# Moving four row stores and the decode scalars of an mLSTM stage in a two-layer decoder step

### Which function is being tuned?

```python
q = einsum('bthd,hde->bthe', xh, w_q)            # 4 heads of 256
k = einsum('bthd,hde->bthe', xh, w_k) / 16
v = einsum('bthd,hde->bthe', uh, w_v)
gates = concat([q, k, v]) @ w_if + b_if          # li, lf = log_sigmoid
# per chunk of 128 tokens (prompt) or per token (samples), carry C, n, m:
num = (q k^T * exp(dmat - m_row)) v + dec * C q
den = sum(sc) + dec * n q
h   = num / max(|den|, exp(-m_row))
C'  = dc * C + sum_s ws v k ;  n' = dc * n + sum_s ws k
...
z = rmsnorm(x) @ w_in_a                          # among others the columns o_pre ("o0_0", "o0_1")
```

### What does the change do?

The last four squares of the last burst are stored by SyncE directly behind the others, ahead of the loads of the `o0` weights, and a wait for them ahead of the sample gates' store is dropped. The six parts of the samples' scalars on VectorE become three, at n = 6, 10 and 11 of the recurrence's loop and not before it and at n = 2 to 6; ScalarE's exponential for them moves from n = 1 to n = 8, and SyncE's stores of them and its first three pair loads from n = 14 to n = 19.

```diff
@@ stage1_sp
             load_qkv(sp, 3, range(3))
-            for n in squares_of_burst(3)[:-4]:
+            for n in squares_of_burst(3):
                 store_squares(sp, n)
@@ stage2_sp
-                if n == 14:
+                if n == 19:
                     pair_scalars_sp(sp)
                     sp.wait_ge(sig("states_saved").sem, 128)
                     for i in range(3):
                         pair_load(sp, i)
@@ stage2_act
-                if n == 1:
+                if n == 8:
                     pair_scalars_act(act)
@@ stage2_dve
             dve.wait_ge(step.sem, step.n)
-            pair_scalars_dve(dve, 0)
             dve.wait_ge(sig("conv_saved").sem, 48)
@@ stage2_dve
-                    if 2 <= n <= 6:
-                        pair_scalars_dve(dve, n - 1)
+                    if n in (6, 10, 11):
+                        pair_scalars_dve(dve, (6, 10, 11).index(n))
@@ gates_sp
             for name in ("o0_0", "o0_1"):
                 load_item(sp, name)
-            for n in squares_of_burst(3)[-4:]:
-                store_squares(sp, n)
             sp.wait_ge(sig("sample_gates_ready").sem, 2)
-            for n in range(len(SQUARES) - 4, len(SQUARES)):
-                sp.wait_ge(*square_stored(n))
@@ pair_scalars_dve
-            elif part == 2:
                 do(nc.vector.scalar_tensor_tensor(out=col(12), in0=col(11), scalar=-1.0, in1=col(7), op0=ALU.mult,
                                                   op1=ALU.max))
                 do(nc.vector.tensor_tensor(col(12), col(11), col(12), ALU.max))
-            elif part == 3:
+            else:
                 do(nc.vector.reciprocal(col(12), col(12)))
                 nc.vector.tensor_tensor(col(13), col(5), col(12), ALU.mult)
                 nc.vector.tensor_tensor(col(14), col(10), col(12), ALU.mult)
                 nc.vector.tensor_copy(col(15), col(5))
-            elif part == 4:
                 do(nc.vector.tensor_scalar(WK32, k, col(6), None, ALU.mult))
-            else:
                 nc.vector.scalar_tensor_tensor(out=NN32, in0=SN, scalar=col(5), in1=WK32,
                                                op0=ALU.mult, op1=ALU.add).then_inc(sig("pair_scalars").up(), 1)
```

### What does the profiler show before the change?

The page is one execution under the profiler, slowest core; times in us unless marked ns, Lnnn a source line. Parts: engine busy times, 40 slices in busy tenths (PEclk is TensorE's granted clock), DMA queues, the critical chain, the costliest instruction groups (busy, mean ns, idle before and its releaser), DMA issues.

```text
span 1714.8 us, 22688 instructions
## 1 busy us (share of the span) xinstructions
PE 1694.7 (99%) x8122; PEld 1295.7 (76%) x8122; DVE 966.3 (56%) x1924; ACT 588.2 (34%) x1441; POOL 520.1 (30%) x551
## 2 busy tenths in 40 slices
PE   9999999999999999999999999999999999999998
PEld 5577765878888888744458888888888888889643
DVE  1455554786666656474662653366436644566775
ACT  1421234554565234352321123331243134533312
POOL 0152200633322002152003552246414643122640
PEclk9999999999999999999999999999999999999999
DMA  8413654856755234451121342236233673845333
GB/s 278 141 63 92 133 109 80 258 172 156 225 176 171 92 93 140 160 186 49 60 100 50 65 126 75 75 98 170 85 98 106 177 211 120 292 148 165 123 111 112
DMA packets 306543, 229.02 MB, mean 134 GB/s; under 512 B 165120, under 2 KB 263456, under 8 KB 306039
## 3 DMA queue, kind: packets, MB, share of 16 engines
q1 hardware_dynamic: 220024, 197.66, 37.8%
q10 hardware_dynamic: 86406, 29.91, 6.8%
HBM read 178.46 MB, written 55.94 MB: 137 GB/s over the span
## 4 chain that ended last, share of the span: by engine, by line
PE 91%; DVE 3%; issue 3%; POOL 2%; ACT 1%; ACTq 0%; DVEq 0%; POOLq 0%
PE PS L3863 51%; PE PS L2680 13%; PE PS L625 4%; PE PS L2216 3%; PE PS L309 3%; PE PS L414 3%; PE PS L2254 2%; PE PS L2227 2%; PE PS L2251 2%; PE PS L1024 1%; PE PS L1017 1%; PE PS L637 1%; DVE WK L788 1%; POOL RING L1303 0%; PE PS L2781 0%
## 5 line engine op out<-in xcount | busy, mean ns | idle before, releaser
L3863 PE MATMUL PS<-HT,RING 128*128 128x258 f32 (+2 forms) x1776 | 443.7, 382 | 1.3 <-issue 1.2
L3863 PEld LDWEIGHTS PS<-HT,RING 128*128 128x128 f32 x1776 | 329.3, 190 | 49.9 <-issue 5.7
L3941 ACT ACTIVATE BIG<-PS 128x256 f32<-128x256 f32 (+2 forms) x140 | 53.7, 383 | 410.0 <-PE PS L3863 405.6
L3863 PE MATMUL PS<-BIG,RING 128*128 128x258 f32 (+1 forms) x656 | 159.1, 381 | 0.0
L3863 PEld LDWEIGHTS PS<-BIG,RING 128*128 128x128 f32 x656 | 123.3, 190 | 18.1 <-issue 0.2
L3863 PE MATMUL PS<-BIG,WK 128*128 128x258 f32 (+1 forms) x448 | 113.5, 384 | 0.9 <-DVE BIG L3327 0.9
L3863 PE MATMUL PS<-HT,CST 128*128 128x256 f32 (+2 forms) x432 | 109.9, 382 | 0.1
L2680 PE MATMUL PS<-BIG 128*128 128x512 f32 x232 | 106.6, 597 | 0.5 <-DVE BIG L4046 0.5
L3863 PEld LDWEIGHTS PS<-BIG,WK 128*128 128x128 f32 x448 | 82.6, 190 | 15.8 <-issue 4.3
L3863 PEld LDWEIGHTS PS<-HT,CST 128*128 128x128 f32 x432 | 79.8, 190 | 11.6 <-DVE BIG L4040 0.9
L625 PE MATMUL PS<-WK,RING 128*128 128x344 f32 x288 | 84.1, 452 | 0.0
(11 more groups left out here) (497 smaller groups left out, 3208.1 us busy)
## 6 DMA issues: line engine op xcount, KB each, us to landing
RING<-in_w_in_a SPq DMA_DIRECT2D x14, 1024.0 KB, 6.4
WK<-in_cache_mem_kv SPq DMA_DIRECT2D x56, 256.0 KB, 5.7
RING<-in_w_kv_b SPq DMA_DIRECT2D x12, 1024.0 KB, 5.3
RING<-in_w_in_b SPq DMA_DIRECT2D x12, 1024.0 KB, 5.5
WK<-in_cache_win SPq DMA_DIRECT2D x40, 256.0 KB, 5.1
window_key_value_rows<-WK ACTq DMA_DIRECT2D x148, 64.0 KB, 2.2
RING<-in_w_mkv SPq DMA_DIRECT2D x16, 512.0 KB, 4.9
BIG<-in_x_prompt SPq DMA_DIRECT2D x16, 512.0 KB, 3.2
```

The costliest lines, as they stand in the source:

```text
L3863: last = nc.tensor.matmul(PS[:, bank, 0:mid - lo], weight_block(u // 2, s, k), h_block(layer_of(u), u % 2, t, k), start=(k == 0 and j not ...
L3941: nc.scalar.activation(part(u, n2 if j == 0 else n1, lo, mid), PS[:, banks(u)[0], 0:mid - lo], ACT.Copy).then_inc(sig("projections_copied" ...
```

### How fast was the old version?

| | |
|---|---|
| time, median of 3 runs | 1718.13 us (1716.74 to 1718.23) |
| profiled execution: its own time, its span | 1716.74 us, 1714.8 us |
| TensorE busy (of the span) | 1694.7 us (99%) |
| VectorE busy | 966.3 us (56%) |
| ScalarE busy | 588.2 us (34%) |
| GpSimd busy | 520.1 us (30%) |
| granted TensorE clock, mean | 0.999 |
| chain that ended last: TensorE, VectorE, issue, GpSimd | 91%, 3%, 3%, 2% |

### What did the forecast say?

TensorE was taken to bound both places touched; 12.5 (weights) + 7 (pair product) + 1.5 (inserts) = +21 us, less a little for overlap, gave 1738 us, range 1728 to 1746.

### What happened to the run time?

The edit cost 1.6% of the run time.

The changed kernel took 1746.15 us (median of 4 runs, 1744.46 to 1747.39) against 1718.18 us: 28.0 us more, ratio 1.0158 with a 95% interval of 1.0140 to 1.0177. That is 8 us above the predicted 1738 us and 0.15 us above the upper end of the range, 1746 us. Its profiled execution took 1745.21 us, with a span of 1743.4 us.

The account below looks back on a forecast made before the run.

Parts of the forecast that it names:

- Weights behind the stores: End of stage 1: `o0` weight loads move from 264.48 to about 277.7, land at 282.3; TensorE stands about 12.5 us.
- TensorE runs without a gap up to the recurrence: Before the recurrence: TensorE was taken to run without a gap up to 302 us.
- The pair product late for ScalarE: Recurrence: GpSimd's pair 0 product, behind chunk 5's broadcast and mask, comes at 357; ScalarE wants it before 347.99; TensorE loses about 7 us.
- The inserted parts: VectorE in the recurrence: three inserts of 1 to 1.8 us cost about 2.5 us, old ones about 1: +1.5 us.
- The earlier stores free nothing: End of stage 1: storing the last squares earlier frees nothing that anyone waits for; no gain.
- overlap: Whole kernel: a little taken off the +21 us sum, giving 1738 us.

### Why was the prediction right, and where a step was mis-sized?

The forecast was slower by 20 us (1738 us, range 1728 to 1746); measured were 28 us (1746.15 us), so the direction and the places were right and the size was at the range's upper end, 0.15 us beyond it. The main cause is two independent losses on TensorE, one at the end of stage 1, where it waits for weights that SyncE issues behind sixteen stores, and one in the recurrence, where it waits for inserted VectorE work and for a late product of GpSimd. Each was worth about 12 us when its half of the change ran alone (+11.9 and +11.3 us).

- **Weights behind the stores: about 12.5 us forecast, 12.5 measured, in part by luck.** The forecast was that SyncE, having sixteen stores to issue first, would reach the `o0` weight loads 13 us late, that they land 4.6 us later, and that nothing hides the wait, as the gates product sits inside that projection. SyncE issued them at 278.48 instead of 264.48, and TensorE waited 10.69 us. The wait came out shorter than forecast since TensorE arrived 2.3 us later, for reasons ahead of the change. What the sum left out filled it up: after the wait TensorE's granted clock was 0.50, its lower level of 1.2 GHz, and six products took 3.69 us where they had taken 2.00. With the stores moved and the scalars left alone, the wait was 10.44 us and the recurrence took 99.0 us instead of 99.3. The forecast also said that TensorE runs without a gap up to the recurrence; the kernel before has two waits there, of 1.5 and 0.3 us early in stage 1, which bear on nothing here.

- **The pair product late for ScalarE: 7 us forecast, 7.3 measured, the mechanism right, the price in part by luck.** The forecast chain was: the scalars ready later, so the pair loads go out ahead of chunk 5's row broadcast; GpSimd masks in program order, so the pair product waits for that broadcast; ScalarE, also in order, waits for the product; TensorE loses 7 us. Measured: ScalarE waited 6.75 us and TensorE 5.45, so the wait was over-estimated; with the lower clock behind it, which the forecast left out, that unit of the recurrence (one head of one chunk) took 7.3 us more (10.29 instead of 2.95). The chain began some 6 us later into the recurrence than forecast, as the inserts had held TensorE up, but ScalarE came some 7 us later too. Issuing that one broadcast ahead of the pair loads let ScalarE go without waiting, brought the unit back to 2.95 us and shortened the recurrence from 112.7 to 108.1 us. There the first pair's loads went out 1.9 us earlier and its product was made 9.2 us earlier, so it is the order of the broadcast and the six loads in one queue that makes this share, and not late loads as such.

- **The inserted parts: mis-sized, 1 to 1.8 us each forecast, 4.3, 2.5 and 1.3 us measured.** This is the step that failed. The forecast put their net cost at 1.5 us, 2.5 for the new inserts less 1 for the old. TensorE lost 5.6 us in the two units around the first part and 2.5 us in those around the second, and regained 0.8 us where the old ones had been: 7.3 us net. The sizes fit the durations that the operations of the first two parts had at their old places, where GpSimd was idle. In their new place these ran while GpSimd summed operands in SBUF: a one-column addition took 0.45 to 0.76 us instead of 0.15, the first part 4.3 us instead of 1.4, and TensorE waited 4.03 us behind the first and 2.26 behind the second. With GpSimd's sums moved away and VectorE's program untouched, the first part took 1.3 us, TensorE's wait fell to 0.67 us, the two units around it took 4.9 us less, and the recurrence as a whole 5.5 us less. The third part ran just after GpSimd had finished and was as quick as forecast. The Trainium skill, "SBUF — State Buffer", section "Who interferes with whom", states that a VectorE instruction with two SBUF inputs contends with a GpSimd instruction that reads SBUF; its section "Summary: rules for kernel authors" adds that the second one to issue fully blocks until the first finishes. The traces agree: with the sums moved behind the next mask, an addition that began 0.11 us behind GpSimd's mask took 1.17 us and ended 0.01 us behind it, while in the changed kernel the 32x1 and 128x1 operations with one SBUF input or a PSUM input kept their 0.14 to 0.16 us beside GpSimd's work.

- **The clock: left out.** Three waits of TensorE, of 10.69, 4.03 and 5.45 us, were each followed by a stretch at a lower granted clock: 0.50 in the 4 us from 282, 0.66 in the 5 us from 340, 0.64 in the 8 us from 376. By the products' longer durations that cost 1.7, 1.8 and 1.9 us, 5.4 us in all; it is contained in the 12.5, 5.6 and 7.3 us above. A wait of 2.26 us in the same kernel was not followed by a drop. The Trainium skill, "TensorE: Matmul & The Clock Gate", section "What's actually happening", gives the same two levels, 1.2 GHz when idle and 2.4 GHz when busy; the 0.50 measured right behind the longest wait is its lower one.

- **"The earlier stores free nothing": right.** With the stores moved alone, the recurrence behind them became no shorter beyond 0.3 us: 99.0 us instead of 99.3.

In numbers, between the two traces: 2.3 us ahead of the change (not explained, in unchanged code; six kernels with the same TensorE program up to there differ by up to 2.2 us), 12.5 at the end of stage 1, 13.4 in the recurrence, 0.5 behind it. Of the recurrence's 13.4 us, 9.7 are TensorE's longer waits (15.9 us in total against 6.2) and 3.7 the lower clock behind two of them. The traces differ by 28.6 us and the forecast was 20. The 8.6 us between them are 5.8 in the inserts, 2.3 ahead of the change, 1 that the forecast took off for overlap, 0.5 behind the recurrence and 0.3 in the pair product, less 1.3 in the units behind it.

Open: the two halves alone add to 23 us and the whole change to 28, with overlapping intervals. A kernel with the broadcast and GpSimd's sums both moved was not tried.

### What carries over to other kernels?

Before moving a DMA forward in a queue, look at what stands behind it: here sixteen stores took SyncE 11.5 us to issue and pushed back by that much the weight loads behind them, which started 14.0 us later in all. Price an operation with the trace of the place where it will run, not of the place it leaves: look at what the neighbour engine does to the same memory in that stretch. And when a long wait of TensorE is forecast, add what the clock takes behind it: here 1.7 to 1.9 us behind waits of 10.69, 4.03 and 5.45 us, and some 3 us behind one of 10.44 us in the kernel with the stores moved alone.

### What did the runs show of the hardware?

- VectorE's two-input operations on SBUF lengthened from 0.15 to as much as 1.17 us beside GpSimd's tensor operations, ending with GpSimd's own end within 0.01 us in two cases read off (333.61 beside 333.60, 334.71 beside 334.70). One larger operation with one SBUF input lengthened too: a multiplication of 32x256 took 0.52 us while GpSimd worked, in the kernel before, and 0.33 us with GpSimd idle, in the changed one.
- The granted clock fell behind the waits of 10.69, 4.03 and 5.45 us of the changed kernel and did not behind its wait of 2.26 us. The length of the wait alone does not decide it. Behind waits of 2.13 us (GpSimd idle at the first part), 2.30 us (scalars moved alone) and 2.36 us (the broadcast issued ahead of the pair loads) it fell to 0.50, 0.50 and 0.56 in the 2 us from 350, 340 and 354. It did not fall behind 2.13 us in the kernel before, nor behind 2.85 and 2.99 us in two of the other kernels. What decides between these is not shown.
- A fall lengthened products of 128x257 from 0.22 us apiece (four in 0.87 us) to as much as 0.43 (four in 1.71 us).
